# Gate stage by pairs of groups, with 32-row comparisons

### What does this kernel compute?

```python
def one_block(xb):
    q = (xb @ w_query).reshape(nb, PEER_N_HEADS, 2, PEER_D_HALF)
    sc = jnp.einsum('nhcd,hckd->nhck', q, sub_keys).astype(jnp.float32)
    top_s, top_i = lax.top_k(sc, PEER_TOPK)
...
    best_s, best_pos = lax.top_k(cand_s, PEER_TOPK)
    idx = jnp.take_along_axis(cand_i, best_pos, axis=-1)
    gate = jax.nn.softmax(best_s, axis=-1).astype(xb.dtype)
    u = expert_u[idx]
    v = expert_v[idx]
    act = jax.nn.gelu(jnp.einsum('nhkd,nd->nhk', u, xb), approximate=False)
    return jnp.einsum('nhk,nhkd->nd', gate * act, v)
```

### What does the change do?

A step handles a pair of groups, eight tokens. The features lie in DRAM as before and are read back so that four tokens fill 32 partitions; the comparison matmuls take 32 rows each, four for a pair on partitions 0, 32, 64 and 96, into the four banks 4 to 7. The comparisons of the next pair are issued inside this pair, ahead of the fourth product. VectorE compares six of the eight tokens in one instruction and ScalarE the other two (Relu with the gate's value as scale); VectorE multiplies `big` for eight tokens in one instruction. `oha` keeps four buffers of four tokens, `ohb` two of eight.

```diff
--- before.py
+++ after.py
@@ -125,7 +125,8 @@
         small = sb("small", [P, 8, T])
         lbt = sb("lbt", [P, 6, KC])
         aexp = sb("aexp", [HEADS, 1])
-        bank = [ctx.enter_context(nc.psum_tensor(f"bank{i}", [P, 512], F32)) for i in range(8)]
+        banks = ctx.enter_context(nc.psum_tensor("banks", [P, 8, 512], F32))
+        bank = [banks[:, i, :] for i in range(8)]
 
         flat = big[:, :, :].rearrange("p a b -> p (a b)")
 
@@ -233,6 +234,7 @@
         lt_v = sem("lt_v")
         oha_done = sem("oha_done")
         ohb_done = sem("ohb_done")
+        ohb_act = sem("ohb_act")
         xa_mm = sem("xa_mm")
         xb_mm = sem("xb_mm")
         signs_mm = sem("signs_mm")
@@ -308,11 +310,11 @@
 
 
         oha = [hhi[:, 2 * r:2 * r + 2, :].rearrange("p a (b k) -> p (a b) k", k=P) for r in range(4)]
-        ohb = [raw[:, 2 + r // 2, 4 * (r % 2):4 * (r % 2) + 4, :] for r in range(4)]
+        ohb = [raw[:, 2 + r, :, :] for r in range(2)]
         whole = work(26112, 512, 4).bitcast(U32)
         feat = work(26624, 2048).bitcast(BF16).rearrange("p (c f k) -> p c f k", c=4, f=FEAT)
         feat_rows = small[:, :, :].rearrange("p a b -> p (a b)").bitcast(BF16) \
-            .rearrange("p (c s k) -> p c s k", c=4, s=8)
+            .rearrange("p (s k) -> p s k", s=32)
         feat_out_t = [nc.dram_tensor(f"feat{n}", [4, P, FEAT, P], BF16).ap() for n in range(2)]
 
         def level_bank(n, b):
@@ -368,7 +370,7 @@
                                 before = plo, pat[prev] + COUNT[prev] - RAW + r + 1
                             if name[0] == "v" and r == 2:
 
-                                sp.wait_ge(gate_mm, 64 * int(name[1]) + 64)
+                                sp.wait_ge(gate_mm, 32 * int(name[1]) + 32)
                         else:
                             before = lo, at[name] + RAW * i + r - RAW + 1
                         load(name, i, r, before)
@@ -666,24 +668,32 @@
 
                 act.wait_ge(lt_v, layer + 1)
                 act.wait_ge(feat_out, 16 * layer + 16)
-                act.dma_start(feat_rows, feat_out_t[layer].rearrange("c (s t) f k -> (t f) c s k", s=8)) \
-                    .then_inc(feat_in, 16)
+                for c in range(2):
+                    act.dma_start(feat_rows[64 * c:64 * c + 64], feat_out_t[layer][2 * c:2 * c + 2]
+                                  .rearrange("b (s t) f k -> (t f) (b s) k", t=8)).then_inc(feat_in, 16)
                 stream(f"u{layer}", gelu, 26)
 
 
 
-                for n in range(64):
-                    act.wait_ge(xa_mm, 64 * layer + n + 1)
-                    if n >= 4:
-
-                        act.wait_ge(gate_mm, 64 * layer + n - 3)
-                    nc.scalar.activation(oha[n % 4], bank[4 + n % 2][:, :].rearrange("p (n k) -> p n k", n=4),
-                                         ACT.Relu).then_inc(oha_done, 1)
+                for m in range(32):
+                    if m >= 2:
+
+                        act.wait_ge(gate_mm, 32 * layer + m - 1)
+                    for q in range(2):
+                        act.wait_ge(xa_mm, 64 * layer + 2 * m + q + 1)
+                        nc.scalar.activation(oha[2 * (m % 2) + q], bank[4 + q].rearrange("p (n k) -> p n k", n=4),
+                                             ACT.Relu).then_inc(oha_done, 1)
+                    act.wait_ge(ohb_done, 32 * layer + m + 1)
+                    for t in range(6, 8):
+                        a = 8 * m + t
+                        ins = nc.scalar.activation(ohb[m % 2][:, t, :], bank[7][:, P * (t - 4):P * (t - 3)],
+                                                   ACT.Relu, scale=gate_t[:, a:a + 1])
+                    ins.then_inc(ohb_act, 1)
 
                 def c_hi(j, r):
 
                     nc.scalar.activation(hhi[:, r, :], col(j), ACT.Copy).then_inc(chi, 1)
-                act.wait_ge(gated, 64 * layer + 64)
+                act.wait_ge(gated, 32 * layer + 32)
                 name = f"v{layer}"
                 c_hi(0, 0)
                 c_hi(1, 1)
@@ -997,28 +1007,36 @@
 
                 pe.wait_ge(evac, EVAC[f"u{layer}"] + 128)
 
-                pe.wait_ge(feat_in, 16 * layer + 16)
-
-                def matches(n):
-
-                    for c, done in ((0, xa_mm), (1, xb_mm)):
-                        nc.tensor.matmul(bank[4 + 2 * c + n % 2][:, :], feat_rows[:, 2 * c + n // 32, n % 32 // 4, :],
-                                         signs[:, 4 * (n % 4):4 * (n % 4) + 4, :], start=True,
-                                         stop=True).then_inc(done, 1)
+                pe.wait_ge(feat_in, 32 * layer + 32)
+
+                def matches(m):
+
+                    for c in range(2):
+                        for q in range(2):
+                            u = 2 * c + q
+                            nc.tensor.matmul(bank[4 + u], feat_rows[32 * u:32 * u + 32, m, :],
+                                             signs[32 * u:32 * u + 32, 4 * u:4 * u + 4, :], start=True,
+                                             stop=True).then_inc((xa_mm, xb_mm)[c], 1)
                 matches(0)
-                matches(1)
-                for n in range(64):
-                    pe.wait_ge(oha_done, 64 * layer + n + 1)
-                    pe.wait_ge(ohb_done, 64 * layer + n + 1)
-                    if n >= 4:
-
-                        pe.wait_ge(gated, 64 * layer + n - 3)
-                    for t in range(4):
-                        ins = nc.tensor.matmul(bank[n % 4][:, P * t:P * (t + 1)], oha[n % 4][:, t, :].bitcast(F32),
-                                               ohb[n % 4][:, t, :], start=True, stop=True)
+                for m in range(32):
+                    pe.wait_ge(ohb_done, 32 * layer + m + 1)
+                    if m >= 2:
+
+                        pe.wait_ge(gated, 32 * layer + m - 1)
+                    for q in range(2):
+                        pe.wait_ge(oha_done, 64 * layer + 2 * m + q + 1)
+                        if q:
+                            pe.wait_ge(ohb_act, 32 * layer + m + 1)
+                        for t in range(4):
+                            if q == 0 and t == 3 and m < 31:
+
+                                pe.wait_ge(oha_done, 64 * layer + 2 * m + 2)
+                                pe.wait_ge(ohb_act, 32 * layer + m + 1)
+                                matches(m + 1)
+                            ins = nc.tensor.matmul(bank[2 * (m % 2) + q][:, P * t:P * (t + 1)],
+                                                   oha[2 * (m % 2) + q][:, t, :].bitcast(F32),
+                                                   ohb[m % 2][:, 4 * q + t, :], start=True, stop=True)
                     ins.then_inc(gate_mm, 1)
-                    if n < 62:
-                        matches(n + 2)
 
 
                 pe.wait_ge(lt_v, layer + 1)
@@ -1526,26 +1544,27 @@
                 dve.wait_ge(lt_v, layer + 1)
 
 
-                def multiply(n):
-                    dve.wait_ge(gate_mm, 64 * layer + n + 1)
-                    v = big[:, :, 4 * n:4 * n + 4]
-                    nc.vector.tensor_tensor(v, v, bank[n % 4][:, :].rearrange("p (n j) -> p j n", n=4),
+                def multiply(m):
+                    dve.wait_ge(gate_mm, 32 * layer + m + 1)
+                    v = big[:, :, 8 * m:8 * m + 8]
+                    a = 2 * (m % 2)
+                    nc.vector.tensor_tensor(v, v, banks[:, a:a + 2, :].rearrange("p a (n j) -> p j (a n)", n=4),
                                             ALU.mult).then_inc(gated, 1)
 
                 dve.wait_ge(evac, EVAC[f"u{layer}"] + 128)
-                for n in range(64):
-                    dve.wait_ge(xb_mm, 64 * layer + n + 1)
-                    if n >= 4:
-
-                        dve.wait_ge(gate_mm, 64 * layer + n - 3)
+                for m in range(32):
+                    dve.wait_ge(xb_mm, 64 * layer + 2 * m + 2)
+                    if m >= 2:
+
+                        dve.wait_ge(gate_mm, 32 * layer + m - 1)
                     nc.vector.scalar_tensor_tensor(
-                        out=ohb[n % 4], in0=bank[6 + n % 2][:, :].rearrange("p (n k) -> p n k", n=4), scalar=0.0,
-                        in1=gate_t[:, 4 * n:4 * n + 4].unsqueeze(2).to_broadcast([P, 4, P]), op0=ALU.is_gt,
+                        out=ohb[m % 2][:, 0:6, :],
+                        in0=banks[:, 6:8, :].rearrange("p a (n k) -> p (a n) k", n=4)[:, 0:6, :], scalar=0.0,
+                        in1=gate_t[:, 8 * m:8 * m + 6].unsqueeze(2).to_broadcast([P, 6, P]), op0=ALU.is_gt,
                         op1=ALU.mult).then_inc(ohb_done, 1)
-                    if n >= 2:
-                        multiply(n - 2)
-                multiply(62)
-                multiply(63)
+                    if m:
+                        multiply(m - 1)
+                multiply(31)
 
 
                 name = f"v{layer}"
```

### Where does the old version spend its time?

How to read it: one execution, slowest core, us unless ns; L and a number is a source line. 1 busy time by engine, 2 the same in 40 slices (tenths; PEclk the granted TensorE clock), 3 DMA queues, 4 the chain that set the end, 5 groups by cost and what they waited for, 6 DMA issues and landing times.

```text
span 2264.6 us, 42191 instructions
## 1 busy us (share of the span) xinstructions
PE 2129.7 (94%) x14503; PEld 1963.1 (87%) x14530; DVE 1132.4 (50%) x1867; ACT 1073.6 (47%) x1560; POOL 1266.9 (56%) x624
## 2 busy tenths in 40 slices
PE   6987899999999999999988888999999999999998
PEld 5986799999999888888878878999999988888886
DVE  5867419980003954444425641799200097444444
ACT  4654354445444455445545434544454444555443
POOL 0152579898884045555557425799888703544552
PEclk9998999999999999999999989999999999999999
DMA  4441445555562065666634324454556503666663
GB/s 146 159 124 55 149 140 176 181 168 198 179 201 84 1 197 194 194 194 192 190 122 144 103 70 130 155 170 166 183 196 201 158 1 121 193 192 191 194 193 102
DMA packets 97710, 345.69 MB, mean 153 GB/s; under 512 B 10480, under 2 KB 14064, under 8 KB 97264
## 3 DMA queue, kind: packets, MB, share of 16 engines
q1 hardware_dynamic: 94512, 340.67, 47.3%
q10 hardware_dynamic: 3136, 4.19, 0.7%
HBM read 341.68 MB, written 3.15 MB: 152 GB/s over the span
## 4 chain that ended last, share of the span: by engine, by line
PE 53%; issue 25%; POOL 21%; DVE 1%; POOLq 0%; ACT 0%; another core or an unknown queue 0%; DVEq 0%; ACTq 0%
PE bank L1038 31%; POOL wlo L399 20%; PE bank L721 14%; PE bank L1017 5%; PE bank L1005 2%; PE bank L764 0%; DVE big L1072 0%; POOLq L403 0%; POOLq L398 0%; DVE rstd L1070 0%; DVE big L1559 0%; ACT hhi L680 0%; POOL hlo L433 0%; POOL big L417 0%; POOL big L416 0%
## 5 line engine op out<-in xcount | busy, mean ns | idle before, releaser
L399 POOL TENSOR_TENSOR wlo<-raw,whi 128x1024 fp32r<-128x1024 f32 x360 | 910.1, 2536 | 457.3 <-ACT whi L445 456.3
L721 PE MATMUL bank<-hhi,whi 128*128 128x256 f32 x3072 | 882.4, 287 | 63.9 <-DVE hlo L1082 26.4
L721 PE MATMUL bank<-hlo,whi 128*128 128x256 f32 x3072 | 876.2, 285 | 0.0
L721 PE MATMUL bank<-hhi,wlo 128*128 128x256 f32 x3072 | 875.8, 285 | 0.0
L445 ACT ACTIVATE whi<-raw 128x1024 fp32r<-128x1024 f32 x640 | 675.7, 1056 | 382.6 <-PE bank L1038 333.8
L721 PEld LDWEIGHTS bank<-hhi,whi 128*128 128x128 f32 x3072 | 597.0, 194 | 72.2 <-issue 51.2
L433 POOL TENSOR_TENSOR hlo<-big,hhi 128x256 fp32r<-128x256 f32 x256 | 352.7, 1379 | 515.6 <-ACT hhi L685 515.5
L721 PEld LDWEIGHTS bank<-hlo,whi 128*128 128x128 f32 x3072 | 597.0, 194 | 0.1
L721 PEld LDWEIGHTS bank<-hhi,wlo 128*128 128x128 f32 x3072 | 596.5, 194 | 0.0
L1555 DVE TENSOR_TENSOR wlo<-raw,whi 128x1024 fp32r<-128x1024 f32 x256 | 316.7, 1238 | 367.1 <-ACT whi L445 366.9
L1038 PE MATMUL bank<-whi,hhi 128*128 128x512 f32 x1024 | 315.4, 389 | 3.4 <-POOL hlo L433 3.4
(11 more groups left out here) (229 smaller groups left out, 1323.8 us busy)
## 6 DMA issues: line engine op xcount, KB each, us to landing
raw<-w_u SPq DMA_DIRECT2D x256, 512.0 KB, 3.5
raw<-w_v SPq DMA_DIRECT2D x256, 512.0 KB, 4.1
raw<-w_ssd_in SPq DMA_DIRECT2D x40, 512.0 KB, 3.5
raw<-w_q SPq DMA_DIRECT2D x32, 512.0 KB, 3.6
raw<-w_hgrn_in SPq DMA_DIRECT2D x32, 512.0 KB, 3.5
raw<-w_ssd_out SPq DMA_DIRECT2D x16, 512.0 KB, 3.5
raw<-w_hgrn_out SPq DMA_DIRECT2D x8, 512.0 KB, 3.5
big<-keys SPq DMA_DIRECT2D x2, 1024.0 KB, 6.4
```

What stands on the lines that cost most here:

```text
L399: nc.gpsimd.tensor_tensor(wlo[:, r, :, :], raw[:, r, :, :], whi[:, r, :, :].bitcast(F32), ALU.subtract).then_inc(lo_pool, 1)
L721: ins = nc.tensor.matmul(out, w[:, r, k, :], h[:, k, :], start=start and n == 0, stop=stop and n == 3 * KC - 1, **kw)
```

### How fast was the old version?

| | |
|---|---|
| median of 3 | 2267.93 us (2265.02 to 2268.18) |
| profiled execution's own time | 2266.45 us |
| its span | 2264.6 us |
| TensorE busy | 2129.7 us, 94% |
| VectorE busy | 1132.4 us, 50% |
| ScalarE busy | 1073.6 us, 47% |
| products of the gate stage, L1017 | 135.1 us |
| VectorE's comparison, L1541 | x128, mean 691 ns |
| ScalarE's comparison, L680 | x128, mean 597 ns |

### What was predicted before the run?

Closed loops of about 2.2 us through the single comparison banks were to bound a pair at 2.28 us: 0.37 less, times 64, is 24 us, minus 2 for the ends, 22 us off, 2246 us (2236 to 2262).

### Did it help?

Change in run time: -0.41%.

| | before | after |
|---|---|---|
| median | 2266.43 us (14 runs, 2265.02 to 2268.18) | 2256.21 us (14 runs, 2254.57 to 2264.34) |
| ratio | | 0.9959, 95% interval 0.9952 to 0.9966 |
| profiled execution, its own time | 2266.45 us | 2262.12 us |
| its span | 2264.6 us | 2259.8 us |
| TensorE / VectorE / ScalarE busy | 2129.7 / 1132.4 / 1073.6 us | 2121.2 / 1107.0 / 1104.4 us |

The kernel is 0.41% faster: 10.2 us by the medians, where 22 us were forecast. The profiled execution after the change is one of its slower ones (2262.12 us; mean granted clock 0.978, most have 0.980), so the stages are compared first and the total afterwards.

A forecast was written before the change was run, and what follows sets the result against it.

The forecast's parts named there:

- the ends of the stage: Gate stage: the wider last multiply and wider first comparison cost 1 us a layer, so 2 us off the gain.
- rival scenario: Gate stage: 32-row comparisons run one after another (0.86 us), a pair takes about 2.7 us, 2273 us; chance of slower 0.09.
- closed loop: Gate stage: with single comparison banks, comparison to reader and back to comparison takes about 2.2 us, through ScalarE or VectorE.
- jostling: Gate stage: some jostling on top of loops of about 2.2 us, giving 2.28 us a pair.
- three products and what lies around them: Gate stage, end of the loop through VectorE: three products after the compare and signal, 0.67 us.
- TensorE's own work: Gate stage: with four 32-row comparisons side by side at 0.25 to 0.45 us, TensorE needs about 2.1 us a pair.
- no engine's own work is the pace: Gate stage, per pair: TensorE about 2.1, VectorE about 2.04, ScalarE about 1.75 us; none of these is the pace by itself.
- ScalarE's two small pieces: Gate stage, loop through ScalarE: two small pieces take 0.5 us, beside 1.15 us for two other pieces.
- The following stage is untouched: Stage after the gate stage: the change leaves it as it was, with no term in the sum.

### Why was the prediction wrong in size: pairs fell by 0.24 us and not by 0.37, and the clock took part of it back?

The forecast was 2246 us, 22 us less than before, from a pair of token groups going from 2.65 to 2.28 us, 64 times, less 2 us for the ends of the stage. The kernel went from 2266.4 to 2256.2 us, 10.2 us less. The direction and the kind of limit were forecast; the length of the limiting loop and the effect on the next stage were not.

**The main cause of the gain** is the 32-row form of the comparisons. With the pair structure kept and the comparisons put back to 128 rows, the kernel took 2282.6 us and a pair 2.85 us, against 2256.2 and 2.40. That is more than the 2.65 us of two single groups before, so handling groups in pairs, with single comparison banks, costs time by itself. TensorE is held for 0.33 us by four 32-row comparisons and for 0.86 by four of 128 rows, and VectorE can start 0.53 us behind them and not 1.07. The forecast that they run side by side was right, and so was its rival scenario in kind: with comparisons that take 0.86 us, as 128-row ones do, the kernel is slower than before. It was priced at 2273 us and the run with 128 rows took 10 us more.

By the Trainium skill, "TensorEngine Tiling (Array Packing)", Key Properties, different tiles can run matmuls in parallel, and changing the tiling mode drains TensorE. The first half agrees: the four comparisons show starts within about 0.01 us. The second fits what the two forms show: with 32-row comparisons the products resume 0.33 us after the comparisons start, with 128-row ones 0.22 us after the last of them does, and the comparisons stand 0.21 us behind the last product record with 32 rows and 0.11 with 128. The run with 128 rows also stops them running side by side, so no run here takes the drain away by itself.

**The step that failed** is the length of the closed loop. The four comparison banks are single for a pair, so the next comparisons wait until this pair's are read and used. The forecast had about 2.2 us for it through VectorE and added 0.1 for jostling. The trace has 0.53 (comparison to VectorE's start, forecast 0.45) + 0.96 (compare, 0.95) + 0.05 (signal, 0.1) + 0.87 (three products and what lies around them, 0.67) = 2.41 us. The large miss is the last term: the first product after a pause and the 32-row comparisons after products each lose about 0.1 us, where the forecast took the bare 0.22 us a product. With 128-row comparisons, which need no change of form, the same term took 0.77 us. 0.12 us a pair, 64 times, is 8 us of the 12 that are missing. Moving one token from ScalarE to VectorE lengthened the compare by 0.13 us and the pair by 0.14, which shows that the loop is closed and carries the compare in full.

**A second loop of the same length** was not in the forecast: comparisons, five products, multiply, next compare, three products, next comparisons, over two pairs, about 4.8 us. With the comparisons issued one product earlier the pair stayed (2.43 us on average, 2.32 and 2.55 in turn); with the multiply cut to half width, so that half of the activations keep no gate, it stayed (2.40); with both, it fell to 2.31.

**TensorE's own work** was sized too low as well: the forecast had about 2.1 us a pair. In the kernel with both edits TensorE works without a wait and needs 2.31 us: 0.33 for the comparisons, 1.78 for 16 product records, and about 0.2 more for the first record behind a change of form (0.21 us and not 0.11) and for the gap ahead of the comparisons. So the forecast's 2.28 us a pair lay below what TensorE alone needs, and its view that no engine's own work is the pace was right by 0.1 us only; by these numbers TensorE would have held the pair at 2.31 us even with a closed loop of 2.2. VectorE has 2.18 us of work (forecast 2.04), ScalarE about 1.7. ScalarE's two small pieces were sized at 0.5 us in the loop and took 0.63; that costs nothing in the kernel as changed.

The Trainium skill, "TensorEngine Tiling (Array Packing)", PSUM Bottleneck, says that tiling speeds up TensorE and not the reading of its results. The traces agree: against the run with 128 rows TensorE's comparisons became 0.53 us shorter in a pair, VectorE's reading of them stayed at 0.96 us, and the pair is set by the loop that holds this reading.

**"The following stage is untouched" was wrong.** The last multiply is twice as wide, so the first activations of the next stage are ready later, TensorE stands idle for 2.26 us and not 1.72 ahead of it, and 0.9 to 1.3 us into the stage the granted clock falls from 1.00 to 0.50 (2.4 to 1.2 GHz) and stays down for 3.4 us. The stage takes 349.7 us and not 348.0, in both layers: 3.4 us in all. With the idle time filled by matmuls on zeros (0.53 us left) the clock stayed at 1.00, the stages took 348.0 us and the kernel 2254.0 us; with the half-width multiply, and so 1.72 us of idle time, the clock stayed up as well. Two edits of different kinds that shorten the idle time thus each took the fall away in both layers. The longer idle time does not bring it every time: of the eight stages with 2.26 us of it, one (with 128-row comparisons) kept its clock. In the total the filled idle time shows as 2.2 us, which the runs do not resolve from 0 with certainty.

**The ends** were forecast at 1 us a layer: 0.24 x 32 = 7.7 us a layer by the steady part, 6.8 by the whole stage, so 0.9, as forecast.

The sum: 2 x 6.8 = 13.6 us from the gate stages (layer 1's from the kernel with the idle time filled and otherwise unchanged, 88.1 to 81.5, since the clock fell once inside it in the profiled execution), less 3.4 from the clock behind them, is 10.2 us, what the medians show. That it agrees to the tenth is partly luck: the stretch between the first layer's stages and the second gate stage was 0.4 to 1.3 us longer in six profiled executions than in that of the kernel before, for no cause found, and the sum leaves it out.

### What carries over to other kernels?

When a change merges two steps of a pipeline into one and leaves single buffers between the engines, price the closed loops from one signal to the same signal of the next step, each with its measured start delay, and not only each engine's work; count a change between 128-row and 32-row matmuls in the loop and in TensorE's own work; and look for a loop that spans two steps. Several loops can be equal, so that an experiment on one of them shows nothing: undo two at a time before calling a cause dead. At the seam to the next stage, see how long TensorE is idle before and after the change: half a microsecond more cost 1.7 us in each of the two stages behind it here.

### What did the runs show of the hardware?

- Going from 128-row products to 32-row comparisons and back costs about 0.3 us a time in all. The comparisons start 0.21 us behind the last product record, against 0.11 where they have 128 rows too; the products resume 0.33 us after the comparisons start, against 0.22 after the last 128-row one; and the first product record takes 0.21 us, against 0.11. The Trainium skill, "TensorE: Matmul & The Clock Gate", Measured speedup vs the span model, has 3.07 times for four 32-row matmuls of 512 columns; here, alternating with 128-row products, it is 0.86 to 0.33 us, 2.6 times, and 0.86 to about 0.52, 1.7 times, with the other two losses counted.
- The first product record after a pause of TensorE took 0.21 us and not 0.11, with either form of comparisons; with the 128-row form three products took 0.77 us and not 0.67 for it.
- TensorE's busy time of 60.00 in 60 us hid about 0.1 us of waiting a pair, since its matmul records overlap; the starts of its weight loads showed it (743.04 after 742.83, where the others here are 0.11 us apart).
- An idle time of TensorE of 2.26 us, behind 1 us of matmuls on zeros, was followed by the lower clock in seven of the eight stages read behind it (this change, comparisons one product earlier, seven tokens on VectorE: both layers; 128-row comparisons: one of two); 1.72 us in none of six, and 0.53 us in none of two. Each fall lasted 3.4 us and cost 1.7.
- Activations of 128 columns with a scale per partition took 364 ns each on ScalarE, where 256 columns without one took 385.
